# Splitting the block-diagonal inner products of a chunked recurrence into four quadrant products

**Profiler page.** The page is one execution under the profiler, slowest core; times in us unless marked ns, Lnnn a source line. Parts: engine busy times, 40 slices in busy tenths (PEclk is TensorE's granted clock), DMA queues, the critical chain, the costliest instruction groups (busy, mean ns, idle before and its releaser), DMA issues.

```text
span 2075.2 us, 34581 instructions
## 1 busy us (share of the span) xinstructions
PE 2036.2 (98%) x14138; PEld 1800.7 (87%) x14138; DVE 1295.2 (62%) x2260; ACT 743.1 (36%) x1431; POOL 305.2 (15%) x404
## 2 busy tenths in 40 slices
PE   8999999999989999999999999999999999999998
PEld 8988787778769999999899986898888888888896
DVE  3026767657652566867522325758888888888867
ACT  3126777755422444544311112122222232223323
POOL 0012000001330221221000000011112221122206
PEclk9899999999999999999999999999999999999999
DMA  9323010227572221221221214121111111111112
GB/s 217 125 62 133 12 38 16 86 71 277 206 241 65 58 58 48 63 58 43 72 62 31 62 61 133 41 72 51 42 41 51 48 65 41 41 51 41 61 42 82
DMA packets 140745, 159.12 MB, mean 77 GB/s; under 512 B 25842, under 2 KB 122443, under 8 KB 135724
## 3 DMA queue, kind: packets, MB, share of 16 engines
q1 hardware_dynamic: 132556, 114.14, 18.1%
q0 software_dynamic: 8032, 42.78, 6.6%
HBM read 141.32 MB, written 19.76 MB: 78 GB/s over the span
## 4 chain that ended last, share of the span: by engine, by line
PE 90%; DVE 4%; ACT 2%; SPq 1%; issue 1%; DMA 1%; POOL 0%; DVEq 0%; ACTq 0%; POOLq 0%
PE PS L1014 53%; PE PS L1768 12%; PE PS L1256 4%; PE PS L1344 3%; PE PS L1236 3%; PE PS L1663 2%; PE PS L1208 2%; PE PS L1210 1%; PE PS L1329 1%; DVE arena L2972 1%; PE PS L1571 1%; PE PS L1754 1%; PE PS L1265 1%; PE PS L1128 1%; PE PS L1457 1%
## 5 line engine op out<-in xcount | busy, mean ns | idle before, releaser
L1014 PE MATMUL PS<-x_low,w_high_mlp 128*128 128x344 f32 x1056 | 337.7, 320 | 0.0
L2972 DVE TENSOR_TENSOR arena<-arena,PS 128x512 f32<-128x512 f32 x336 | 225.2, 686 | 95.6 <-PE PS L1768 89.1
L1014 PE MATMUL PS<-x_high,w_low 128*128 128x344 f32 x768 | 246.0, 320 | 0.0
L1014 PE MATMUL PS<-x_high,w_high_mlp 128*128 128x344 f32 x720 | 231.3, 321 | 0.0
L1014 PEld LDWEIGHTS PS<-x_low,w_high_mlp 128*128 128x128 f32 x1056 | 198.3, 188 | 3.1
L1014 PE MATMUL PS<-x_low,w_high_hgrn 128*128 128x344 f32 x600 | 192.8, 321 | 0.0
L2124 ACT ACTIVATE aT<-PS 128x344 f32<-128x344 f32 x90 | 40.9, 455 | 372.7 <-PE PS L1014 313.9
L1768 PE MATMUL PS<-w_down_parts_high,hidden_parts_high 128*128 128x512 f32 x392 | 155.6, 397 | 1.1
L1768 PE MATMUL PS<-w_down_parts_high,hidden_parts_low 128*128 128x512 f32 x392 | 154.3, 394 | 0.0
L1014 PE MATMUL PS<-x_high_a,w_low 128*128 128x344 f32 x480 | 154.1, 321 | 0.0
L1014 PE MATMUL PS<-x_high_b,w_low 128*128 128x344 f32 x468 | 149.9, 320 | 0.0
(11 more groups left out here) (478 smaller groups left out, 5039.1 us busy)
## 6 DMA issues: line engine op xcount, KB each, us to landing
wring<-in_w_in SPq DMA_DIRECT2D x100, 256.0 KB, 3.3
wring<-in_w_up SPq DMA_DIRECT2D x64, 256.0 KB, 3.3
arena<-in_w_down SPq DMA_DIRECT2D x16, 1024.0 KB, 5.0
arena<-in_x_prompt SPq DMA_DIRECT2D x16, 512.0 KB, 3.7
x_high_kept<-x_high_att SPq DMA_DIRECT2D x1, 4128.0 KB, 14.3
arena<-in_w_out SPq DMA_DIRECT2D x2, 2048.0 KB, 7.8
out<-in_cache_win_kv SPq DMA_DIRECT2D x1, 4088.0 KB
out<-arena SPq DMA_DIRECT2D x7, 512.0 KB
```

Source lines behind the costliest of these rows:

```text
L1014: mm = pe.matmul(out, w, x, start=(start and k == 0 and i == 0), stop=(stop and k == tiles - 1 and i == 2))
L2972: ins = dve.tensor_tensor(y, y, sums, ALU.subtract if m == 4 else ALU.add)
```

**Starting point.**

| what | value |
|---|---|
| median of 3 runs | 2066.88 us |
| profiled execution | 2075.2 us span |
| TensorE busy | 2036.2 us (98%) |
| TensorE weight loads busy (they overlap) | 1800.7 us (87%) |
| VectorE busy | 1295.2 us (62%) |
| ScalarE busy | 743.1 us (36%) |
| GpSimd busy | 305.2 us (15%) |
| share of TensorE in the chain that ended last | 90% |

**Task.**

```python
HGRN_CHUNK, B_HEADS, B_DK, B_DV = 32, 8, 128, 64
def step(s, inp):                        # one chunk of 32 tokens
    qc, kc, vc, lf = inp
    lc = jnp.cumsum(lf, axis=1)
    qt = qc * jnp.exp(lc)
    kt = kc * jnp.exp(-lc)
    a = jnp.where(tril, jnp.einsum('bchk,bshk->bhcs', qt, kt), 0.0)
    o = jnp.einsum('bhcs,bshv->bchv', a, vc) + jnp.einsum('bchk,bhkv->bchv', qt, s)
    ...
    return s, o
```

**Modification.** Each inner product of a tile becomes four, one for each 32x32 block on the diagonal of `atm`: the block's 32 rows of values give 32 rows of the output. What is computed is the same, since the rest of `atm` is 0.

```diff
-                pe.matmul(PS[:, 3 + wstep(h, 8) % 5, DV * t:DV * (t + 1)], atm[:, t, :], vt[:, t, DV * h:DV * (h + 1)],
-                          start=(t == 0), stop=False, skip_group_check=True)
+                for j in range(4):
+                    rows = slice(CH * j, CH * (j + 1))
+                    pe.matmul(PS[rows, 3 + wstep(h, 8) % 5, DV * t:DV * (t + 1)], atm[rows, t, rows], vt[rows, t, DV * h:DV * (h + 1)],
+                              start=(t == 0), stop=False, skip_group_check=True)
```

**Forecast.** TensorE was taken to bound the kernel around the inner products. 64 products at 0.343 us instead of 0.235 add 6.9 us; without form-change cost, 2061 us. A little under full cost gave 2073 us, range 2063 to 2082 us.

**After the run.** New time over old: 1.0054, so slower.

| kernel | median | runs | ratio to before, 95% interval |
|---|---|---|---|
| before | 2068.40 us | 7 (2066.18 to 2074.51) | |
| with the change | 2077.74 us | 7 (2075.42 to 2085.74) | 1.0054 [1.0036, 1.0072] |

A forecast was written before the change was run, and what follows sets the result against it.

The forecast's parts named there:

- the change of form: Inner products among projection products: entering and leaving the small form costs 0.20 us per product; without it 2061 us.
- What bounds the kernel: Around the first head's inner products TensorE is busy all 7.00 us; a product's cost moves the end almost in full.
- The blocks run beside each other: Diagonal blocks of a product overlap like the state products' column groups: 18.4 ns a pass, 0.147 us for eight.
- the strongest rival: Four blocks do not overlap, each as long as the whole product: 45 us more, 2112 us; slower by over 0.5%: 0.24.
- The price of a lone product: An inner product after the change: 0.147 us of passes plus 0.20 us for form changes, 0.343 us instead of 0.235.
- All 64 products alike: Eight heads of eight tiles: the full added cost taken over all 64 products, 6.9 us or 0.3%.
- The likeliest outcome it named: Whole kernel: time within 0.5% of before, chance 0.72; forecast 2073 us.

**Why the prediction was right in its direction and too low.**

**The main cause.** Each inner product stands alone between 128x128 projection products, so splitting it into 32x32 blocks makes TensorE change its form 56 times and back. A product then takes 0.45 us in place of 0.235, and the stretch that holds these 56 products grew by 12.0 us, from 266.3 to 278.3 us. That it is the change of form and not the products is shown by two runs: with only one of the four blocks multiplied the product still took 0.43 us and the kernel 2077.7 us, while with all four blocks and four tiles set together, 14 changes in place of 56, the stretch fell to 264.5 us and the kernel took 2064.6 us (2066.3 for the kernel before on that chip). It is not the grouping either: whole products set four tiles together left the stretch up to its last group at 264.1 us, as before the change.

**What bounds the kernel: right.** The prediction held that TensorE is busy without a gap there, so that what a product costs there is added to the end almost in full. The step between products grew by 0.22 us, times 56 is 12.3 us, and the stretch grew by 12.0. The time grew by 9.3 us, with an interval from 7.4 to 14.9 that holds both.

**The blocks run beside each other: right.** The clear loss named as the strongest rival, four blocks one after another for 45 us, did not come. Eight passes on four blocks cost 0.45 us, only 0.02 us more than two passes on one block; eight passes on one block, in the last head of the run with one block in four, cost 0.76 us.

**The price of a lone product: too low.** The prediction took a block of 32 passes of the products with the states, 0.59 us, divided it evenly into 18.4 ns a pass, and added 0.20 us for entering and leaving: 0.343 us for eight passes. The measured price is 0.45 us. Part of the fixed price lies inside the block of 32. Call one pass on each of the four blocks a round: from two rounds (0.45 us) to eight (0.78 us) each adds 0.055 us, and on one block alone two passes cost 0.43 us and eight 0.76, again 0.055 us each. So the two rounds of a lone product are 0.11 us, less than the 0.147 us forecast, and 0.32 to 0.34 us is left, an extrapolation to no passes, where the prediction had 0.20. The term that was mis-sized is the change of form; a block of one size can't be split into a fixed and a running part.

**All 64 products alike: wrong.** The eight products of the last head are set four tiles together, and there the split saved 0.11 us per group (0.78 us for 0.89), where the prediction had added 0.108 us for each product. Both errors together: 6.9 us were forecast for the sum, of which the prediction took a little less, 6 us; the trace shows 12.3 less 0.2 us. The time lies in the stated range because that left 9 us above the forecast, not because the price was right: a lone product added 0.22 us, twice the 0.108 forecast. The likeliest outcome it named, within half a per cent with a chance of 0.72, is just missed by the medians (0.54%), and the interval, 0.36 to 0.72%, does not decide it.

**What stands behind the price.** Before the change the weights of an inner product were loaded while the projection product ahead of it ran, 0.15 us before its own multiplication. At a change of form the loads stood still for 0.21 us, 58 times and 12.5 us in all, and the first load started only with its own multiplication; on the way back the first large load did so too, where it had come 0.03 us ahead before. Not all of the 12.5 us is lost time, as the multiplications ahead were still running. By the starts, 0.09 of the 0.22 us lies between the projection product and the first small pass (0.25 us for 0.16) and 0.11 between that and the projection product behind (0.25 for 0.14). The Trainium skill, "TensorEngine Tiling (Array Packing)", section "Key Properties", states: "Mode switching requires drain". This trace agrees as far as the loads go, none of which came ahead across a change (708.49 and 708.74 us); that the array had run empty it does not show, as the ends of multiplications are modelled. The page gives no price. With the columns alone split the price was the same, a step of 0.92 us, so a change of the columns' division is enough. A split of the rows alone was not tried, and what inside TensorE makes up the third of a microsecond is not shown.

**What to carry to other kernels.**

Small products cost little by themselves, but a change between forms of the array, in and out, costs about a third of a microsecond here: count the changes before the passes, and of the passes those that follow each other on the same block. A split into blocks is worth trying only where several products of that form can stand in a row, rather than one by one between large products. To price such a change from a trace, take blocks of two sizes and part the fixed price from the running one.

**What the runs showed of the hardware that was not expected.**

A lone 32x32 product of two passes between large products took 0.43 us, nearly twice the 0.235 us of the whole 128x128 product that it is a part of. And four row groups writing their own 32 rows of one bank showed no penalty: 32 passes on the diagonal blocks took 0.58 us (717.29 to 717.87), as did the 32 passes of the products with the states, which use all rows (0.58 us, 718.46 to 719.04 in the trace with the change).
